# Layer norm statistics on TensorE by 32-column tiles with 32-bit totals, interleaved with the gated blocks of the attention branch

### Which function is being tuned?

```python
def _layernorm(x, g, b):
    x32 = x.astype(jnp.float32)
    mu = jnp.mean(x32, axis=-1, keepdims=True)
    var = jnp.mean(jnp.square(x32 - mu), axis=-1, keepdims=True)
    y = (x32 - mu) * lax.rsqrt(var + EPS)
    return (y * g.astype(jnp.float32) + b.astype(jnp.float32)).astype(x.dtype)

def _conv_module(glu_in, prev, dw_w, dw_b, ln_g, ln_b, w_conv_out):
    a, g = jnp.split(glu_in, 2, axis=-1)
    z = a * jax.nn.sigmoid(g)
    zp = jnp.concatenate([prev.astype(z.dtype), z], axis=1)
    y = lax.conv_general_dilated(zp, dw_w[:, None, :].astype(z.dtype), (1,), 'VALID',
                                 dimension_numbers=('NWC', 'WIO', 'NWC'),
                                 feature_group_count=D_CONV) + dw_b
    y = _layernorm(y, ln_g, ln_b)
    y = y * jax.nn.sigmoid(y)
    return y @ w_conv_out, zp[:, -(CONV_W - 1):]
...
    g_a, g_b = jnp.split(jax.nn.sigmoid(proj[..., o4:]), 2, axis=-1)
...
    y_a = att @ w_attn_out
    y_b, new_conv = _conv_module(glu_in, prev, dw_w, dw_b, conv_ln_g, conv_ln_b, w_conv_out)
    x = x + gt1 * ((g_a * y_a + g_b * y_b) @ w_out)
```

### What does the change do?

The sums are made by quarters of the partitions of PSUM: four chunks go side by side, chunk `g` of a half through a 128x32 matrix of ones into partitions 32g to 32g+31, and the two halves of the chunks accumulate. The six partial results are copied to SBUF in 32 bits (ScalarE the sums, VectorE the squares), and six 32-bit matmuls with a 128x128 matrix of 1/32 add the four quarters. In the sequence, the squares of the first half stand ahead of the first gated blocks, and the second half, the copies and the totals stand between the gated blocks of chunk 1 of "a". There are four buffers of squares for each block instead of two. Two gated blocks are held to banks 0 and 1, and normalisation and swish come one gated block later.

```diff
--- before.py
+++ after.py
@@ -192,7 +192,8 @@
         self.gt = sb("gt", [128, 2, D], F32)
         self.fgrow = sb("fgrow", [128, D], F32)
         self.identb = sb("identb", [128, 128], BF16)
-        self.onesb = sb("onesb", [128, 128], BF16)
+        self.onesb = sb("onesb", [128, 32], BF16)
+        self.quarters = sb("quarters", [128, 128], F32)
         self.vecT = sb("vecT", [128, 8, 11], F32)
         self.modT = sb("modT", [128, 4, 8, 5], F32)
         self.scT = sb("scT", [128, 8, 5], BF16)
@@ -243,9 +244,10 @@
         self.tokst = [cut(104552 + 1024 * i, [256], F32) for i in range(4)]
         self.ccb = cut(110696, [2, D], BF16)
         self.zrow = cut(110696, [D], F32)
-        self.ysq = [[cut(110696 + 2304 * i + 768 * k, [384], BF16) for k in range(3)] for i in range(2)]
 
         self.M = cut(18432, [8, NQ], BF16)
+        self.ysq = [[cut(36864 + 2304 * i + 768 * k, [384], BF16) for k in range(3)] for i in range(4)]
+        self.parts = [cut(27648 + 1536 * k, [384], F32) for k in range(6)]
         self.mu = cut(36864, [NQ], F32)
         self.rstd = cut(41472, [NQ], F32)
         self.th = [cut(46080 + 1536 * i, [384], F32) for i in range(3)]
@@ -637,29 +639,49 @@
                                          start=(k == 0), stop=(k == 7), tile_position=(0, 32 * g))
             m.then_inc(done.sem, done.count(("y", s, c, i)))
 
-    def pe_conv_stats(self, s):
+    def pe_stat_quarters(self, s, half):
+
 
         nc, pe = self.nc, self.pe
         done = self.sig("pe_stat")
-        sums = [self.claim((4, 5, 6)[bi], ("sum", s, bi), self.sig("act_ln")) for bi in range(3)]
-        squares = [self.claim((7, 0, 1)[bi], ("sqs", s, bi), self.sig("dve_ln")) for bi in range(3)]
         by = ("act_sq", "dve_sq", "pool_sq")
-        for c in range(8):
-            pe.wait_ge(self.sig("act_conv"), ("u", s, c))
-            for bi, (n0, n1) in enumerate(NB):
-                nc.tensor.matmul(sums[bi][:, 0:384], lhsT=self.onesb[:, :], rhs=self.uT[:, c, n0:n1], start=(c == 0), stop=(c == 7))
-                pe.wait_ge(self.sig(by[bi]), (s, c))
-                m = nc.tensor.matmul(squares[bi][:, 0:384], lhsT=self.onesb[:, :], rhs=self.ysq[c % 2][bi], start=(c == 0), stop=(c == 7))
-                m.then_inc(done.sem, done.count((s, c, bi)))
+        chunks = [(g, 4 * half + g) for g in range(4)]
+        for bi, (n0, n1) in enumerate(NB):
+            if half == 0:
+                sums = self.claim(2 + bi, ("psum", s, bi), self.sig("act_ln"))
+                squares = self.claim(5 + bi, ("psqs", s, bi), self.sig("dve_ln"))
+            else:
+                sums, squares = self.banks[2 + bi], self.banks[5 + bi]
+            pe.wait_ge(self.sig("act_conv"), ("u", s, 4 * half + 3))
+            pe.wait_ge(self.sig(by[bi]), (s, 4 * half + 3))
+            for g, c in chunks:
+                nc.tensor.matmul(sums[32 * g:32 * g + 32, 0:384], lhsT=self.onesb[:, :], rhs=self.uT[:, c, n0:n1], start=(half == 0),
+                                 stop=(half == 1), tile_position=(0, 32 * g))
+            for g, c in chunks:
+                m = nc.tensor.matmul(squares[32 * g:32 * g + 32, 0:384], lhsT=self.onesb[:, :], rhs=self.ysq[g][bi], start=(half == 0),
+                                     stop=(half == 1), tile_position=(0, 32 * g))
+            m.then_inc(done.sem, done.count(("quarters", s, half, bi)))
+
+    def pe_stat_totals(self, s):
+
+        nc, pe = self.nc, self.pe
+        done = self.sig("pe_stat")
+        for bi in range(3):
+            for k, what, by in ((bi, "sum", "act_ln"), (3 + bi, "sqs", "dve_ln")):
+                pe.wait_ge(self.sig(by), ("p" + what, s, bi))
+                ps = self.claim(2 + k, (what, s, bi), self.sig(by))
+                m = nc.tensor.matmul(ps[:, 0:384], lhsT=self.quarters[:, :], rhs=self.parts[k], start=True, stop=True)
+            m.then_inc(done.sem, done.count(("totals", s, bi)))
 
     def gated_sequence(self, s):
 
 
-        order = [("a", 0, bi) for bi in range(3)] + [("y", 7, bi) for bi in range(3)] + [("stats", 0, 0)]
+        order = [("squares", 0, 0)] + [("a", 0, bi) for bi in range(3)] + [("y", 7, bi) for bi in range(3)]
+        order += [("quarters", 0, 0), ("squares", 1, 0), ("a", 1, 0), ("quarters", 1, 0), ("parts", 0, 0), ("a", 1, 1), ("totals", 0, 0), ("a", 1, 2)]
         extra = [("row", 0, 0), ("row", 0, 1), ("mod", 3, 0), ("mod", 3, 1), ("mod", 4, 0), ("mod", 4, 1)]
         for which in ("a", "b"):
             for c in range(8):
-                if (which, c) != ("a", 0):
+                if (which, c) not in (("a", 0), ("a", 1)):
                     order += [(which, c, bi) for bi in range(3)]
                 if s == 0 and c % 2 == 1 and extra:
                     order.append(extra.pop(0))
@@ -673,8 +695,12 @@
         for kind, c, i in self.gated_sequence(s):
             if kind == "y":
                 self.pe_piece(s, kind, c, i)
-            elif kind == "stats":
-                self.pe_conv_stats(s)
+            elif kind == "quarters":
+                self.pe_stat_quarters(s, c)
+            elif kind == "totals":
+                self.pe_stat_totals(s)
+            elif kind in ("squares", "parts"):
+                pass
             elif kind == "row":
                 self.pe_row(c, i, self.ring(0, 8))
             elif kind == "mod":
@@ -687,6 +713,8 @@
         done = self.sig("pe_gate")
         if which == "b":
             pe.wait_ge(self.sig("act_mix"), ("ln", s, 7, 2))
+
+        held = (which, c) == ("a", 1) and bi < 2
         group = f"g{which}{c // 2}"
         v = self.weight(s, group)
         n0, n1 = NB[bi]
@@ -694,7 +722,7 @@
         branch = lambda kc: self.chunk_blocks(self.attT, kc, n0, n1) if which == "a" else self.uT[:, kc, n0:n1]
         for part, c0, x, by in (("gate", (c % 2) * 128, hidden, "act_gate"), ("out", 256 + (c % 2) * 128, branch, "dve_gate")):
             key = (part, which, s, c, bi)
-            ps = self.claim(self.ring(0, 8), key, self.sig(by))
+            ps = self.claim(self.ring(0, 2 if held else 8), key, self.sig(by))
             for kc in range(8):
                 m = nc.tensor.matmul(ps[:, 0:384], lhsT=v[:, kc, c0:c0 + 128], rhs=x(kc), start=(kc == 0), stop=(kc == 7))
             m.then_inc(done.sem, done.count(key))
@@ -959,13 +987,17 @@
         for kind, c, i in self.gated_sequence(s):
             if kind == "y":
                 self.act_piece(s, kind, c, i)
-            elif kind == "stats":
+            elif kind == "squares":
+                self.act_squares(s, c)
+            elif kind == "parts":
+                self.act_parts(s)
+            elif kind == "totals":
                 self.act_stats(s)
             elif kind in ("a", "b"):
                 self.act_gate(s, kind, c, i)
                 if kind == "a":
 
-                    for k in self.ln_after(3 * c + i - 4):
+                    for k in self.ln_after(3 * c + i - 5):
                         self.act_ln(s, *k)
 
     def act_gate(self, s, which, c, bi):
@@ -986,19 +1018,29 @@
                                  bias=self.vecT[:, c, 4:5], scale=self.vecT[:, c, 3:4])
         i.then_inc(done.sem, done.count(("ln", s, c, bi)))
 
+    def act_squares(self, s, half):
+        act, nc = self.act, self.nc
+        sq = self.sig("act_sq")
+        act.wait_ge(self.sig("pe_attn"), ("pt", s, len(self.attention_steps()) - 1))
+        if half == 1:
+            act.wait_ge(self.sig("act_conv"), ("u", s, 7))
+            act.wait_ge(self.sig("pe_stat"), ("quarters", s, 0, 0))
+        for g in range(4):
+            act.wait_ge(self.sig("act_conv"), ("u", s, 4 * half + g))
+            i = nc.scalar.activation(out=self.ysq[g][0], in_=self.uT[:, 4 * half + g, 0:384], func=AF.Square)
+            i.then_inc(sq.sem, sq.count((s, 4 * half + g)))
+
+    def act_parts(self, s):
+        ln = self.sig("act_ln")
+        for bi in range(3):
+            self.act.wait_ge(self.sig("pe_stat"), ("quarters", s, 1, bi))
+            self.act_copy(self.parts[bi], self.bank(("psum", s, bi))[:, 0:384], ln, ("psum", s, bi))
+
     def act_stats(self, s):
         act, nc = self.act, self.nc
-        sq = self.sig("act_sq")
         ln = self.sig("act_ln")
-        act.wait_ge(self.sig("act_conv"), ("u", s, 7))
-        act.wait_ge(self.sig("z_stored"), s)
-        for c in range(8):
-            if c >= 2:
-                act.wait_ge(self.sig("pe_stat"), (s, c - 2, 0))
-            i = nc.scalar.activation(out=self.ysq[c % 2][0], in_=self.uT[:, c, 0:384], func=AF.Square)
-            i.then_inc(sq.sem, sq.count((s, c)))
         for bi, (n0, n1) in enumerate(NB):
-            act.wait_ge(self.sig("pe_stat"), (s, 7, bi))
+            act.wait_ge(self.sig("pe_stat"), ("totals", s, bi))
             i = nc.scalar.activation(out=self.mu[:, n0:n1], in_=self.bank(("sum", s, bi))[:, 0:384], func=AF.Copy, scale=1.0 / D)
             i.then_inc(ln.sem, ln.count(("sum", s, bi)))
         for bi, (n0, n1) in enumerate(NB):
```

(63 more changed lines are left out.)

### Where does the old version spend its time?

The page is one execution under the profiler, slowest core; times in us unless marked ns, Lnnn a source line. Parts: engine busy times, 40 slices in busy tenths (PEclk is TensorE's granted clock), DMA queues, the critical chain, the costliest instruction groups (busy, mean ns, idle before and its releaser), DMA issues.

```text
span 1367.7 us, 27541 instructions; the slowest of 8 cores (1355.7 to 1367.7 us)
## 1 busy us (share of the span) xinstructions
PE 1284.6 (94%) x9680; PEld 725.3 (53%) x9680; DVE 592.4 (43%) x1610; ACT 532.2 (39%) x1430; POOL 322.5 (24%) x435
## 2 busy tenths in 40 slices
PE   1799999999999899999999999999999989999997
PEld 1465554555654565565445655555655446666443
DVE  0356676385226322223473477646721722222125
ACT  2545666454116411113352377645511631111012
POOL 1103454210336100001221255432033510000121
PEclk9999999999999999999999999999999999999999
DMA  9916555578651533864528354457334063344223
GB/s 172 226 35 136 109 108 101 105 182 154 124 93 32 93 62 66 155 149 102 133 107 164 72 123 94 99 118 201 63 67 80 10 119 68 64 78 92 49 57 125
DMA packets 36259, 143.07 MB, mean 105 GB/s; under 512 B 7385, under 2 KB 9433, under 8 KB 26389
## 3 DMA queue, kind: packets, MB, share of 16 engines
q0 software_dynamic: 12432, 83.65, 35.0%
q1 hardware_dynamic: 23693, 57.67, 15.2%
HBM read 193.56 MB, written 11.40 MB: 150 GB/s over the span
## 4 chain that ended last, share of the span: by engine, by line
PE 79%; DMA 6%; ACT 5%; DVE 4%; issue 4%; POOL 1%; SPq 1%; DVEq 0%; POOLq 0%; ACTq 0%
PE psum_all L754 24%; PE psum_all L699 17%; PE psum_all L772 11%; PE psum_all L617 6%; DMA wsl<-wg 6%; PE psum_all L482 5%; PE psum_all L636 4%; PE psum_all L723 2%; PE psum_all L567 2%; ACT arena L901 2%; DVE hT L1160 1%; PE psum_all L583 1%; DVE arena L1268 1%; ACT arena L812 1%; POOL arena L1658 1%
## 5 line engine op out<-in xcount | busy, mean ns | idle before, releaser
L754 PE MATMUL psum_all<-hT,wsl 128*128 128x384 bf16 x2112 | 346.8, 327 | 9.7 <-DMA wsl<-wg 5.8
L754 PEld LDWEIGHTS psum_all<-hT,wsl 128*128 128x128 bf16 x2112 | 206.5, 98 | 148.4 <-issue 13.9
L1486 DVE TENSOR_TENSOR arena<-psum_all,arena 128x384 bf16<-128x384 f32 x132 | 73.5, 558 | 265.6 <-PE psum_all L754 259.8
L772 PE MATMUL psum_all<-wsl,arena 128*128 128x512 bf16 x792 | 172.9, 379 | 0.0
L1042 ACT ACTIVATE arena<-psum_all 128x384 bf16<-128x384 f32 x132 | 64.7, 492 | 267.5 <-PE psum_all L754 263.6
L1606 POOL TENSOR_TENSOR arena<-arena 128x384 bf16<-128x384 f32 (+2 forms) x152 | 125.9, 849 | 141.1 <-DVE arena L1275 141.1
L901 ACT ACTIVATE arena<-arena 128x193 f32<-128x193 f32 x288 | 127.6, 445 | 78.0 <-DVE arena L1268 77.8
L299 POOL DMA_DIRECT2D wsl<-wg x68 | 37.4, 551 | 504.8 <-PE psum_all L754 245.6
L699 PE MATMUL psum_all<-hT,wsl 128*128 128x384 bf16 x768 | 141.2, 327 | 4.1 <-DMA wsl<-wg 2.0
L617 PE MATMUL psum_all<-hT,wsl 128*128 128x416 bf16 (+2 forms) x768 | 142.8, 331 | 0.1
L699 PE MATMUL psum_all<-arena,wsl 128*128 128x384 bf16 x768 | 141.5, 327 | 0.0
(11 more groups left out here) (119 smaller groups left out, 1312.2 us busy)
## 6 DMA issues: line engine op xcount, KB each, us to landing
wsl<-wg POOLq DMA_DIRECT2D x68, 1024.0 KB, 10.4
arena<-xp SPq DMA_DIRECT2D x34, 512.0 KB, 11.1
wsl<-wd POOLq DMA_DIRECT2D x8, 1408.0 KB, 10.3
yp<-arena SPq DMA_DIRECT2D x16, 512.0 KB, 2.7
arena<-arena SPq DMA_DIRECT2D x64, 78.2 KB, 2.1
arena<-arena SPq DMA_DIRECT2D x64, 78.2 KB, 2.1
arena<-arena SPq DMA_DIRECT2D x64, 78.1 KB, 3.3
arena<-arena SPq DMA_DIRECT2D x64, 78.1 KB, 3.2
```

The source lines that it names most:

```text
L754: m = nc.tensor.matmul(ps[:, 0:384], lhsT=v[:, kc, c0:c0 + 128], rhs=self.hT[:, kc, n0:n1], start=(kc == 0), stop=(kc == 7))
L772: m = nc.tensor.matmul(bank[t][:, :], lhsT=self.actT[:, 11 * kh + kc, 128 * t:128 * t + 128], rhs=v[:, kc, :], start=(kh == 0 and kc == 0) ...
L1486: i = nc.vector.tensor_tensor(out=self.actT[:, 2 * gi + fc, n0:n1], in0=self.bank(key)[:, 0:384], in1=self.sgs[turn % 2], op=ALU.mult)
```

### What were the times without the change?

| | before |
|---|---|
| median of 3 runs | 1373.5 us (1372.56 to 1374.44) |
| profiled execution, its own time | 1369.22 us |
| span of its slowest core (core 7) | 1367.7 us; the 8 cores 1355.7 to 1367.7 us |
| busy TensorE matmul | 1284.6 us (94%) |
| busy VectorE / ScalarE / GpSimd | 592.4 / 532.2 / 322.5 us (43 / 39 / 24%) |
| granted TensorE clock, core 7 | 0.992 of full |
| chain of waits that ended last | TensorE 79%, DMA 6%, ScalarE 5%, VectorE 4% |

### Faster or slower?

About level: a run takes 0.25% less time than it did.

| | before | after |
|---|---|---|
| time, median of 17 runs | 1373.28 us | 1369.2 us |
| ratio to before | | 0.9975, 95% interval 0.9966 to 0.9984 |
| matmul instructions, whole span | 9680 | 9704 |
| statistics stretch, first / second group | 9.95 / 8.95 us | 7.94 / 7.95 us |

The kernel is 0.25% faster, 3.4 us (0.0025 x 1373.3), with an interval of 2.2 to 4.7 us. The medians include a few runs in which one die ran at a lower clock; the ratio leaves them out.

What follows compares the result with a forecast made beforehand. The prediction took TensorE to bound the kernel where the change acts. Its terms summed to 7.6 us a group against 9.95 and 8.95, so 3.7 us less in all: 1369.8 us, range 1366.5 to 1373.3.

Steps and rivals of the forecast that it cites:

- That TensorE bounds the kernel here: From the last convolution pieces to the gated matmuls behind the statistics, TensorE sets the time; 3.7 us less in all.
- 12 sets of four narrow matmuls: Statistics on TensorE: 48 narrow matmuls run as 12 sets at 0.16 us, 1.9 us a group.
- six 32-bit totals: Statistics on TensorE: six added 32-bit matmuls at 0.65 us, together 3.9 us a group.
- gaps ahead of the first sets: Start of the statistics: with first squares behind attention and second half behind a gated block, first gaps shrink to 0.3 us.
- wait for GpSimd's second squares: Before the second half: four squares at 0.86 us, 3.4 us, outlast the 2.6 us gated block; about 0.6 us waits.
- wait for the bank of a square total: After the totals: next gated block needs a bank VectorE frees after two 0.56 us steps per block; about 0.9 us.
- The price of the totals: One 32-bit total of 384 columns on TensorE: up to 0.72 us by columns from a transpose, taken as 0.65.
- Cheaper totals would mostly turn into a longer bank wait: Behind the totals: time saved on them would mostly return as waiting for the square total's bank; no size given.
- The way to the other side: Second branch waits for the last, later swish step; copies and two-bank hold show: some 3 us a group, 1376 us.
- The chances: Whole kernel: 0.62 for faster by over 0.2%, 0.31 for within 0.2%, 0.07 for slower.

### Why was the prediction right?

It forecast 1369.8 us and faster by 3.7 us; measured were 1369.2 us and a ratio of 0.9975, 3.4 us faster (2.2 to 4.7).

**The main cause.** TensorE is the bound in the gated branches, and the stretch that it spends on the layer norm statistics (from the end of the last convolution pieces to the gated matmuls behind the statistics, without the gated blocks in between) fell from 9.95 and 8.95 us in the two groups to 7.94 and 7.95 us, 3.0 us together. The saving is in TensorE's own time: the 48 wide matmuls, 7.8 us a group, became about 2.0 us of narrow ones and 3.9 us of 32-bit totals, about 1.9 us less. What is not matmul time, waits and changes between narrow and wide tiles, was 2.15 and 1.15 us before and is 2.1 us in both groups after: the gated blocks of 2.6 us, put between the steps, keep it from growing more. Without them the narrow form loses. With the narrow tiles and totals kept but nothing between them, waits of 1.2, 0.7 and 1.0 us for squares stood open in the second group, and the kernel was 0.35% slower than before.

The order does not need the narrow tiles in the same way. With the order kept but wide matmuls, and the banks of sums and squares exchanged, the stretch was 8.15 us and the kernel 1.5 us faster than before (0.3 to 2.7). With the narrow tiles on those same banks it was 6.95 us and 4.7 us faster. So given the order, narrow tiles with their totals save 1.2 us a group, and given wide matmuls the order and its banks save 1.8 and 0.8 us.

**That TensorE bounds the kernel here**, so that a shorter stretch is a shorter kernel, held. From the pieces to the output projection the second group took 128.2 us before and 127.2 after; less the stretch of 8.95 and 7.95 us both leave 119.2, and with exchanged banks and 16-bit totals it is still 119.2 (123.9 - 4.7). In the first group waits for weights differ by core, but the core with the fewest leaves 126.3 us before and 126.5 after.

**Term by term**, in us a group, where the prediction summed 7.6. A wait is counted here from the point where the next matmul could have started, which is 0.16 us ahead of the listed end of the one before it; the lines of the trace list each wait 0.16 us shorter.

| term | predicted | measured |
|---|---|---|
| 12 sets of four narrow matmuls | 1.9 | 2.0 (0.165 a set) |
| six 32-bit totals | 3.9 | 3.87 (first total to the next block, where no wait follows) |
| gaps ahead of the first sets | 0.3 | 0.16 (0.35, less 0.19 by which the first set starts ahead of the listed end of the pieces) |
| wait for GpSimd's second squares | 0.6 | 0.58 (listed 0.42) |
| wait for the bank of a square total | 0.9 | 1.0 (listed 0.83) |
| changes between narrow and wide matmuls | not counted | 0.34 (three) |
| stretch | 7.6 | 7.95 |

The uncounted term makes the 0.35 us by which both groups were forecast too well. From the last narrow set of a half to the gated matmuls it is 0.28 us (274.37 to 274.65), where sets follow each other after 0.16. In the kernel before, the gated matmuls of the second group start 0.16 us after the last wide one of the statistics (932.11 to 932.27 on core 0), so the extra 0.12 us goes with the change of width and not with the gated block. The Trainium skill, "TensorEngine Tiling (Array Packing)", section Key Properties, says that a change of the tiling mode drains TensorE; by that rule, the trace agrees. The same section says that tiles work independently, and here four narrow matmuls of 384 columns take the 0.16 us of one wide one.

**The price of the totals** was an estimate from a 32-bit transpose of 128 columns that held the next matmul off for 0.24 us, at most 0.72 us for 384 columns, of which it took 0.65. Measured were 0.645 us, four times the 0.16 us of a 16-bit matmul of the same columns. The row alone could not have told 0.65 from 0.5; that the number came out so near is partly luck. So is the nearness of 3.7 us forecast to 3.4 measured: by the traces the stretches give 3.0.

**"Cheaper totals would mostly turn into a longer bank wait"** was right. With 16-bit totals the totals fell by 2.9 us and the wait for VectorE's bank grew from 0.83 to 2.67 us, leaving 1.0 us of gain in the stretch. What the prediction did not see is that the clock can fall behind such a wait: six of eight cores in the second group, and five in the first, then took about 1.7 us longer (on core 1 at 0.61 and 0.54 of the clock in the second group), and the whole gain was gone. The kernel came to 0.9989 of before, against 0.9975 for the change.

**The way to the other side** was that the second branch would wait for the last swish steps, that copies and held banks would show too, and that the kernel would take 1376 us. It did not happen: the 119.2 us from the pieces to the output projection without the stretch, which contain the start of the second branch, are as before.

**The chances.** 0.62 was on "faster by over 0.2%". The measured 0.25% is that, but its interval, 0.16 to 0.34%, also holds less.

**Not foreseen**, and small: two blocks leave the ring of banks, so the second group starts four banks further back. Its first gated block waits 0.7 us less and its last convolution pieces about 1 us more, up to 0.4 us lost in sum.

**What stays open.** The stretches explain 3.0 us; the measured 3.4 us has an interval of 2.5 us in width, so the rest can't be told from nothing. The wide run with exchanged banks was 1.5 us faster than before where its stretches give 2.6; its interval (0.3 to 2.7) holds both. Wide matmuls in the new order on the banks of the change were not run without VectorE's statistics in the way, so what the narrow tiles save on exactly those banks is not shown. Nor does a run separate the earlier squares and their four buffers from the gated blocks in between.

### What carries over to other kernels?

In this kernel, cutting matmul columns in a short reduction paid only where other engines' steps between its matmuls were covered. Split the reduction in halves and put independent blocks between, then read which wait is left; that was worth something here even with wide matmuls. Look next at who frees the bank that the following block takes. Here only exchanging the banks of sums and squares, so that the next block takes those which ScalarE frees early, was worth another 1 us a group in the stretch, and it decided whether cheaper matmuls reached the time at all: 16-bit totals gained 4.1 us with the banks exchanged and nothing without. When an engine's steps are reordered, check what its longest operation now stands ahead of: 7.4 us of reciprocals put in front of one bank release left TensorE idle for 3.2 to 3.6 us a group, and the kernel was 7.7 us slower than before in spite of stretches 3.4 us shorter.

### What did the runs show of the hardware?

- A 32-bit matmul of 128x128 by 384 columns occupies TensorE for 0.645 us, against 0.16 us in 16 bits, and stands in the trace as two records of 486 ns.
- Idle time of 2 to 3 us on TensorE was followed, on some cores, by matmuls at half clock. In the profile after, core 1 waited 2.19 us for convolution data, and the 96 narrow matmuls behind it took 5.89 us instead of 4.20 (stretches of 2 us; busy us of TensorE, weight loads, VectorE, ScalarE, GpSimd; the granted clock is the third number from the end):

```profile
266.00:268.00 2.00, 1.06 (x20) 0.62 (x24) 0.00 (x0) 0.00 (x0) 0.00 (x0) 0.99 0.02 8
268.00:270.00 2.00, 2.00 (x24) 0.99 (x20) 0.00 (x0) 0.29 (x1) 0.00 (x0) 0.50 0.03 8
270.00:272.00 2.00, 2.00 (x31) 0.95 (x24) 0.00 (x0) 0.40 (x1) 0.00 (x0) 0.66 0.00 0
272.00:274.00 2.00, 1.84 (x64) 0.98 (x52) 0.00 (x0) 1.48 (x4) 0.00 (x0) 1.00 0.00 0
```

  The clock is 0.50 of 2.4 GHz, its lower level of 1.2 GHz, and is back at 1.00 by 272 us. The surcharge is 1.7 us. The length of the wait alone does not decide it: in the same trace cores 3 and 5 waited 2.20 and 2.27 us for the same data, and their granted clock stayed at 1.00. With 16-bit totals a wait of 2.67 us had the surcharge on six cores and not on two.
- Four 128x32 matmuls side by side, of 384 columns each, start 0.165 us ahead of the next four, against 0.1625 us for one 128x128 matmul of the same columns; each change between the two widths costs about 0.11 us more.
